# Slots of their own for two low parts, sample sums later in VectorE's list, and the old state loaded earlier, in a hybrid decoder step on eight cores

**Profile.** One profiled execution on the slowest core, in us unless ns is written; L12 is line 12 of the kernel. 1 busy time (PEld: TensorE's weight loads), 2 busy tenths in 40 slices (PEclk: granted clock), 3 DMA queues, 4 the chain that ended last, 5 costly groups with the idle time before them and its releaser, 6 DMA issues.

```text
span 474.4 us, 8248 instructions; the slowest of 8 cores (456.1 to 474.4 us)
## 1 busy us (share of the span) xinstructions
PE 442.7 (93%) x3466; PEld 423.2 (89%) x3466; DVE 166.1 (35%) x447; ACT 102.9 (22%) x213; POOL 18.2 (4%) x27
## 2 busy tenths in 40 slices
PE   5993999998999999988999699999999999999995
PEld 2983999997889999988999699889999999999994
DVE  1569611115433423655100115565332222221002
ACT  2583403004323222520231002120220100010000
POOL 0000103003000000000000202000000000000000
PEclk9897999999899999998999969999999999999999
DMA  5883107599410127399970797767988888876001
GB/s 182 316 317 98 60 1 183 170 245 259 103 46 26 46 69 203 94 288 321 334 252 1 216 296 238 236 211 203 318 281 293 289 299 281 268 261 216 1 0 46
DMA packets 25428, 89.76 MB, mean 189 GB/s; under 512 B 3100, under 2 KB 3392, under 8 KB 25264
## 3 DMA queue, kind: packets, MB, share of 16 engines
q1 hardware_dynamic: 23728, 84.45, 56.6%
q0 software_dynamic: 1376, 4.49, 3.6%
q10 hardware_dynamic: 288, 0.30, 0.2%
HBM read 87.27 MB, written 1.95 MB: 188 GB/s over the span
## 4 chain that ended last, share of the span: by engine, by line
PE 79%; DVE 8%; DMA 7%; ACT 2%; issue 2%; SPq 1%; DVEq 0%; ACTq 0%
PE own_ps L558 46%; PE big_ps L823 7%; PE big_ps L578 7%; DMA own<-in_x_own 4%; PE own_ps L578 3%; DMA s_state<-in_state 2%; PE big_ps L620 2%; PE big_ps L621 2%; PE big_ps L622 2%; DMA tok_raw<-in_x_tok 2%; PE task_ps L710 2%; PE task_ps L697 1%; SPq L499 1%; DVE v_part L1193 1%; DVE xt L1162 1%
## 5 line engine op out<-in xcount | busy, mean ns | idle before, releaser
L558 PE MATMUL own_ps<-own,w_raw 128*128 128x130 f32 (+1 forms) x416 | 55.9, 292 | 0.8 <-DVE gate_g L1168 0.5
L558 PEld LDWEIGHTS own_ps<-own,w_raw 128*128 128x128 f32 x416 | 52.4, 190 | 3.9 <-issue 2.1
L578 PE MATMUL big_ps<-xt,w_hi 128*128 128x342 f32 x192 | 50.5, 345 | 4.7 <-ACT xt L903 4.3
L578 PEld LDWEIGHTS big_ps<-xt,w_hi 128*128 128x128 f32 x192 | 33.0, 196 | 8.4 <-ACT xt L903 5.1
L1174 DVE TENSOR_TENSOR gate_up<-own_ps,rstd 128x130 f32<-128x130 f32 x44 | 12.9, 294 | 56.5 <-PE own_ps L558 56.4
L578 PE MATMUL own_ps<-xt,w_hi 128*128 128x342 f32 x96 | 31.4, 327 | 0.0
L558 PE MATMUL own_ps<-hn,w_raw 128*128 128x130 f32 x256 | 29.0, 274 | 0.0
L558 PEld LDWEIGHTS own_ps<-hn,w_raw 128*128 128x128 f32 x256 | 28.8, 190 | 0.0
L620 PE MATMUL big_ps<-w_hi,xt 128*128 128x256 f32 x64 | 19.1, 298 | 7.6 <-ACT k L918 7.6
L578 PE MATMUL big_ps<-xt,w_lo 128*128 128x342 f32 x96 | 23.5, 326 | 0.0
L823 PE MATMUL big_ps<-mix_hi,tok_lo 128*128 128x512 f32 (+3 forms) x64 | 21.6, 338 | 0.0
(11 more groups left out here) (251 smaller groups left out, 802.2 us busy)
## 6 DMA issues: line engine op xcount, KB each, us to landing
w_raw<-in_w_all SPq DMA_DIRECT2D x62, 512.0 KB, 5.7
w_freed<-in_w_all SPq DMA_DIRECT2D x22, 512.0 KB, 6.1
w_tokens<-in_w_all SPq DMA_DIRECT2D x19, 512.0 KB, 5.3
w_late<-in_w_all SPq DMA_DIRECT2D x19, 512.0 KB, 5.0
x_raw<-in_x_all SPq DMA_DIRECT2D x8, 513.0 KB, 15.8
w_raw<-in_w_qk SPq DMA_DIRECT2D x8, 512.0 KB, 6.1
tok_raw<-in_x_tok SPq DMA_DIRECT2D x8, 512.0 KB, 8.2
w_once<-in_w_all SPq DMA_DIRECT2D x4, 512.0 KB, 13.2
```

What stands on the lines that cost most here:

```text
L558: mm = pe.matmul(ps[:, 0:m.shape[1]], w[:, k, :], m, start=first and k == 0, stop=last and k == nk - 1)
L578: mm = pe.matmul(dst[:, 0:PART], w[:, k, :], x[:, k, PART * part:PART * part + PART], start=start, stop=stop)
```

**Starting point.**

| what | value |
|---|---|
| time, median of 3 runs | 475.46 us (475.2 to 476.16) |
| profiled execution | 476.2 us, span 474.4 us on the slowest core (5) |
| spans of cores 0 to 7 | 456.1, 472.4, 474.1, 459.9, 466.4, 474.4, 474.2, 460.5 us |
| TensorE busy | 442.7 us, 93% of the span |
| VectorE, ScalarE busy | 166.1 us (35%), 102.9 us (22%) |
| wait of TensorE at the first values, cores 1, 2, 3, 5, 6 | 7.6 us on each |
| wait of TensorE for the old state, cores 1, 2, 3, 5, 6 | 3.5, 3.6, 1.3, 4.3, 3.5 us |
| 16 small matmuls of the task `columns` (L774), at 66.7 us | 1.84 us |
| load of the decay table of the last head, issued | at 182.0 us; DMA busy share from 176 to 190 us 0.73 |
| start of the unit of panel 4, of `turn_v1` behind panels 8 and 9 | 72.0 us, 93.1 us |
| a panel's load, from issue to landing (`w_raw`) | median 5.7 us |

**Task.**

```python
hn = _rms_norm(x, norm_mix[l])
proj = hn @ w_in
rq, rk, rv, rg, aq, ak, av, gr, ga = jnp.split(proj, np.cumsum(COL_SIZES)[:-1].tolist(), axis=-1)
...
cross = jnp.einsum('nihd,nhdv->nihv', q, s0) * inner[None, :, :, None]      # s0: old state of the sample
s1 = s0 * jnp.exp(c * log_gamma)[None, :, None, None] + jnp.einsum(
    'njhd,njhv->nhdv', k * tail[None, :, :, None], v)
...
merged = jax.nn.sigmoid(gr) * r_branch + jax.nn.sigmoid(ga) * a_branch
x = x + merged @ w_out
hn = _rms_norm(x, norm_ffn[l])
gate, up = jnp.split(hn @ w_gate_up[l], 2, axis=-1)
x = x + (jax.nn.silu(gate) * up) @ w_down[l]
y = _rms_norm(x, norm_final)
```

**Modification.** Three things. Slots 4 and 5 (`LOW`) are kept out of the ring until panel 8; they hold the low parts of panels 2 and 3, whose raw panels so stay whole, and the load of panel 8 waits for the end of the values. `sample_values` moves in VectorE's list from ahead of `low(2)` to behind the sums of squares of all tokens. The old state gets a place over `prob_t`, and its load waits for the last values of the attention (`values11`) and stands behind the last decay load in GpSimd's list, no longer behind `mix_tokens`.

```diff
--- before.py
+++ after.py
@@ -90,17 +90,18 @@
 SPLITS = [N_K0, N_K0 + 1, N_V0, N_V0 + 1] + [N_RK + h for h in range(HEADS)]
 
 
-FREED, ONCE, TOKENS, LATE = range(8, 12), range(12, 16), range(16, 20), range(20, 25)
+LOW, FREED, ONCE, TOKENS, LATE = range(4, 6), range(8, 12), range(12, 16), range(16, 20), range(20, 25)
+FIRST_LOW = N_V1
 FIRST_FREED, FIRST_ONCE, FIRST_TOKENS, FIRST_LATE = N_RG + RING, N_RG + RING + 4, N_RV + 12, N_RV + 16
 N_SLOTS = LATE[-1] + 1
 
 
 def ring_plan():
 
-    queue, slots, before, use = list(range(RING)), [], [], []
+    queue, slots, before, use = [i for i in range(RING) if i not in LOW], [], [], []
     last, count = [-1] * N_SLOTS, [0] * N_SLOTS
     for n in range(PANELS):
-        for first, more in ((FIRST_FREED, FREED), (FIRST_ONCE, ONCE), (FIRST_TOKENS, TOKENS), (FIRST_LATE, LATE)):
+        for first, more in ((FIRST_LOW, LOW), (FIRST_FREED, FREED), (FIRST_ONCE, ONCE), (FIRST_TOKENS, TOKENS), (FIRST_LATE, LATE)):
             if n == first:
                 queue = list(more) + queue
         i = queue.pop(0)
@@ -295,7 +296,6 @@
         rog = at(R1 + 17152, "rog", [KT, T])
         merged_f = at(R1 + 27552, "merged_f", [KT, T])
         x2 = at(R1 + 40032, "x2", [KT, T])
-        s_state = at(R1 + 44192, "s_state", [HEADS, DV])
         diag = at(R1 + 48288, "diag", [2 * HEADS, P])
         s_next = at(R1 + 52384, "s_next", [HEADS, DV])
         s_row = at(R1 + 56480, "s_row", [AH * SK])
@@ -352,6 +352,7 @@
         x_rstd = at(R4 + 9280, "x_rstd", [SEQ])
         gate_g = at(R4 + 9280, "gate_g", [KT, T])
         prob_t = at(R4 + 13440, "prob_t", [384])
+        s_state = at(R4 + 13440, "s_state", [HEADS, DV])
 
 
         own_ps = ctx.enter_context(nc.psum_tensor("own_ps", [P, 2, 512], F32))
@@ -405,7 +406,7 @@
                     return buf[:, i - first, 0:TILES_IN[n]]
 
         def lo_of(n):
-            return w_lo[:, SLOT[n]]
+            return w_lo[:, LOW[n - N_V0] if n in (N_V0, N_V0 + 1) else SLOT[n]]
 
         def hi_of(n):
             return w_hi[:, SPLITS.index(n) % HI]
@@ -473,6 +474,9 @@
 
                 if BEFORE[n] >= 0:
                     panel_done(sy, BEFORE[n])
+                if n == FIRST_LOW:
+
+                    sy.wait_ge(big_done, B_V0 + 2)
                 if n == FIRST_FREED:
 
                     panel_done(sy, N_RG - 1)
@@ -607,7 +611,7 @@
 
                 hi, lo = weights(N_V0)
                 weights(N_V0 + 1)
-                h, l = SPLITS.index(N_V0) % HI, SLOT[N_V0]
+                h, l = SPLITS.index(N_V0) % HI, LOW[0]
                 for b in range(2):
                     ps = big_slot(B_V0 + b)
                     for q in range(4):
@@ -1126,11 +1130,12 @@
                 gp.wait_ge(dec_ready, 2 * (h - 1) + 1)
                 load_decay(h)
 
+            gp.wait_ge(task_done, TASK[f"values{ITEMS - 1}"] + 1)
+            gp.dma_start(s_state[:], a["state"]).then_inc(late_loaded["state_loaded"], 16)
             gp.wait_ge(big_done, B_U + 1)
             gp.tensor_copy(mixed[:, :, :, P:T], own[:, :, P:T].unsqueeze(2).to_broadcast([P, KT, HEADS, 2])).then_inc(sample_mixed, 1)
 
             gp.wait_ge(big_done, B_U + KT)
-            gp.dma_start(s_state[:], a["state"]).then_inc(late_loaded["state_loaded"], 16)
             gp.dma_start(s_keys[:], a["s_keys"]).then_inc(late_loaded["keys_loaded"], 16)
             gp.dma_start(s_row[0:1, :], a["c_sample"]).then_inc(late_loaded["bias_loaded"], 16)
             gp.dma_start(s_vals[:], a["s_vals"]).then_inc(late_loaded["vals_loaded"], 16)
@@ -1195,7 +1200,6 @@
                             if k < KT - 1:
                                 step(ins)
                     ins.then_inc(v0_summed, 1)
-                dve.wait_ge(v0_summed, 2)
 
             dve.memset(warm[:], 0.0).then_inc(warm_set, 1)
             low_piece(0, slice(0, EARLY_K))
@@ -1212,7 +1216,6 @@
                     dve.tensor_tensor(own_sq[:], xo_sq[:, 0, :], xo_sq[:, 1, :], ALU.add).then_inc(own_summed, 1)
                     step(dve.tensor_tensor(x_sample[:], own[:, :, P], gains[:, 0, :], ALU.mult))
                     step.settle()
-            sample_values()
             low(2)
             low(3)
             task_read(dve, "own_sum")
@@ -1231,6 +1234,7 @@
                 if k > 1:
                     dve.wait_ge(x_summed, k - 1)
                 dve.tensor_tensor(sq_sum[:], sq_sum[:], sq_x[:, k % 2, :], ALU.add).then_inc(x_summed, 1)
+            sample_values()
 
             def best(i):
```

**Estimate beforehand.** The prediction took TensorE, busy for 93% of the span, to bound the kernel. Its terms, 5.8 + 3.8 + 2.8 - 0.3 = 12.1 us saved, gave 463.4 us, range 460.8 to 467.0.

**Outcome.** Faster: a run takes 2.9% less time than it did.

The changed kernel took 461.5 to 462.3 us where the kernel before took 474.7 to 476.2 us. That is 0.971 of its time, 95% interval 0.969 to 0.974, or 13.6 us less. In the profiled execution of the changed kernel (482.8 us) cores 0, 1, 4 and 5 show a granted clock of 0.81 from about 265 to 425 us; such slower executions, which the kernel before has too, are left out of all times, and such cores are not read in that stretch.

The account below looks back on a forecast made before the run.

Parts of the forecast that it names:

- The gap before the values: Between keys and values: TensorE restarts at about 39.1 instead of 44.88 us, held only by ScalarE's squares, saving 5.8 us.
- The clock at that gap: Over the values' matmuls: 1.9 us lost to lowered clock, 1.0 us counted back; the 1.8 us left may still lower it.
- The wait for the old state: At TensorE's wait for the state: issued about 80 us earlier, the load costs nothing, minus 3.5 to 4.3 us.
- slack that a later wait gives back: Rival on the state's wait: early load alone would gain only 0 to 2 us; no chance given.
- The clock behind the state: At sixteen small matmuls behind the state, 3.55 us against 1.84 at full clock: 1.8 us counted back.
- The ring with two slots less: Early panel loads: panels 8 and 9 wait for the values' end, yet no stall is expected.
- the rival by which the emptier early queue would speed the tokens: Early loads: 1 MB less in the first queue would land tokens sooner, 2 us or more faster; no chance given.
- The sample sums during the values: On VectorE: the moved sums run at about 50 to 56 us, under the matmuls of the values.
- The 0.3 us set aside for collisions of the state's load: Near 182 us, where the state's 512 KB go out and transfers have room: 0.3 us cost for what collides.

**Why the prediction was right, and which of its terms were off.**

The prediction was 463.4 us, and the kernel took 461.5 to 462.3: 13.6 us off the time before, where the sum said 12.1. The main cause of the gain is that TensorE, the limit of this kernel, stands still for 1.7 to 4.4 us instead of 7.6 us before the values and not at all for the old state, and with that runs at half clock for less time: never behind the state, and before the values only on some cores. The two parts, each put alone into the kernel before, gave 5.8 us (low slots and late sample sums) and 7.6 us (the early load of the old state); together they gave 13.6.

- **The gap before the values: right in its mechanism, though the gap that is left differs by core.** The prediction had TensorE wait 1.8 instead of 7.6 us and start the values at 39.1 us, because ScalarE would then be held only by its own squares. In the changed kernel the values start at 37.4 to 39.5 us, and on four of the eight cores the gap is 1.65 to 1.71 us. On core 7 it is 2.2 us because the keys ended earlier (at 35.8 us, where core 6 has 36.6), and on core 3 it is 4.4 us because the keys ended at 35.1 us and ScalarE, which had waited 2.4 us for tokens, ended its squares only at 38.2. With this part alone the slowest core had 3.3 us left.
- **The clock at that gap: 1.0 us was counted; the cores differ.** Behind the gap of 1.67 us the granted clock stayed at 1.00 and the values took 24.1 us; behind 2.17 us on core 7 and 4.4 us on core 3 it fell and they took 25.7 and 26.5, as in the kernel before (25.4 to 26.5), while behind 2.23 us on core 5 it stayed at 1.00 and they took 24.1. That this is idleness was shown by a kernel that kept the gap and filled it with matmuls nobody needs: clock 1.00 and 24.0 to 24.3 us on all eight cores. The gap was put at 6.8 us with its clock, and the low slots and late sums alone gave 5.8; on the slowest core of that kernel the values took 25.8 us, so little of the clock came back there.
- **The wait for the old state: right.** It was 3.5 to 4.3 us on the cores that ended last, and no core waits for it now. It was not slack that a later wait gives back: the early load alone gave 7.6 us.
- **The clock behind the state: mis-sized, 1.8 us counted where 3.5 to 5 were lost on the cores that ended last.** This is the step that failed. The price was taken from one row, sixteen small matmuls in 3.55 instead of 1.84 us, as if the low clock had ended with them. It went on for some 5.5 us more, in which TensorE did full-sized units: on the slowest core the granted clock was 0.50 from 272 to 278 us and 0.75 from 278 to 284 us, and it was back at 1.00 at 281 us, 9.4 us after the wait. That core needed 67.2 us from the end of the token mixing to the attention's projection, and every core needs 58.1 with the early load: 9.1 us, of which 4.3 were the wait. With the wait kept but filled with matmuls, cores 0, 1 and 4 took 61.6 to 61.7 us, so the clock alone was worth 3.4 us on core 1 against its 65.1. The wait and its clock were put at 5.6 us, and the early load alone gave 7.6.
- **The ring with two slots less: right, it costs nothing.** With the slots alone the kernel took 0.9993 of its time (0.998 to 1.001). No core of the changed kernel waits for a panel between 60 and 115 us. That also settles the rival by which the emptier early queue would speed the tokens: with the slots alone the keys ended at a median of 36.8 us over the cores, and before at 36.6.
- **The sample sums during the values: right.** On core 6 they run at 49.1 to 55.0 us, and the values end at 62 us.

The Trainium skill, "TensorE: Matmul & The Clock Gate", Part 1: The HAM clock gate, says that half clock is the array's default and that activity releases it. The traces agree: 0.50 behind the wait, 1.00 where the same wait was filled with work.

The two errors, 1.0 us too much and 2.0 us too little, partly cancelled in the sum, and that the total came within 1.5 us is in part luck. The 0.3 us set aside for collisions of the state's load was not measured by itself.

**What to carry to other kernels.**

Price a stall of TensorE by two things: its own length, and all that runs at half clock behind it; read the second from the granted clock stretch by stretch until it is back at 1.00, not from the first slow instruction. On eight cores take the stall's price from the cores that end last: here the wait for the state was 1.0 us on some and 4.3 us on others. When one engine no longer holds up the work in front of a gap, look at what the next engine has in its list, because its list sets how much of the gap stays.

**What the runs showed of the hardware that was not expected.**

- **The length of a gap alone did not decide whether the clock fell.** Before the values, 2.17 us lowered it on core 7 of the changed kernel and 2.23 us on core 5 did not. Below, the first two rows are core 7 and the last two core 5; the third figure from the end is the granted clock.

```profile
34.00:40.00 6.00, 3.83 (x23) 3.58 (x22) 5.93 (x12) 4.91 (x9) 0.00 (x0) 0.86 0.58 175
40.00:46.00 6.00, 6.00 (x46) 6.00 (x46) 5.48 (x6) 4.45 (x5) 0.00 (x0) 0.86 0.01 3
...
34.00:40.00 6.00, 3.77 (x27) 3.53 (x26) 5.96 (x12) 5.99 (x11) 0.00 (x0) 1.00 0.52 128
40.00:46.00 6.00, 6.00 (x54) 6.00 (x53) 5.55 (x6) 3.69 (x5) 0.00 (x0) 1.00 0.13 50
```

  With the low slots and late sums alone 2.98 us kept the clock at 1.00 on core 0 and 2.58 us lowered it on core 6. At the old state of the kernel before, a wait of 1.0 us was followed by 0.74 over 267 to 273 us on core 4 and by 1.00 on cores 0 and 7. TensorE ran at half clock for 3 to 6 us behind the gap of 7.6 us, and for 7 to 10 us behind the waits of 3.5 to 4.3 us. What sets these lengths, no run here settles.
- **The second core of a pair waited longer for the same load.** In the kernel before the state's 512 KB landed in 6.5 to 6.9 us on cores 0, 3, 4 and 7, which reached that point ahead of cores 1, 2, 5 and 6 (9.1 to 9.8 us). With the ring changed alone the early ones were 0, 2, 5 and 7 (6.4 to 6.6 us), and the late ones 1, 3, 4 and 6 (9.1 to 9.4). One core of each pair, 0 with 1, 2 with 3, 4 with 5, 6 with 7, each time the one that came first, had the short wait. From 267 to 272 us, which holds its wait, core 5 moved 271 GB/s; core 0 moved 384 from 256.5 to 261.5 us, which holds its own. The Trainium skill, "HBM Reference", says that the two cores of a pair share the bandwidth of one memory; the traces fit that, but no run here had one core of a pair stand still, so the cause is not shown.
